# One core, a hybrid state-space / attention network: the state-space stage rebuilt

## What was changed

The input map is laid out by lag from 0 up, so that no table of reversed powers is made; powers above the fourth are no longer tabulated, and the upper half of the map is always made from the lower one, by VectorE alone for groups 16 to 31. B is loaded in long rows and turned by 32 TensorE transposes into PSUM. The sines of the table of phases come from one rounded product (turns per chunk times the chunk's number) and two ScalarE Sine passes, where five rounds of complex products built it. The skip term d * u is added to lag 0 of the strips by one TensorE product with diagonal blocks, where VectorE added it to y. ScalarE scales x's rows, VectorE did; GpSimd zeroes M, ScalarE did. Gelu reads the turned y at once. The first block of the GLU goes through pairs of k tiles for both token tiles. The order of the lists is changed with it. Cut to its core (tile declarations, semaphores and the smaller moves left out):

```diff
-                    eng.dma_start(M[GH * i:GH * (i + 1), part, c4, i:L, :, :],
+                    k = L - 1 - i
+                    eng.dma_start(M[GH * k:GH * (k + 1), part, c4, i:L, :, :],
...
+            pool.wait_ge(bb_ok, 1)
+            for k in range(8):
+                pool.memset(M[:, k // 4, k % 4, :, :, :].rearrange("p t x h -> p (t x h)"), 0.0).then_inc(m_zero, 1)
...
+            pe.wait_ge(bn_in, 32)
+            for c in range(2):
+                for h in range(GH):
+                    last = tr(PS[:, 6 + c, h * GI:(h + 1) * GI],
+                              BR[:, c, :, :].rearrange("g x (n h) -> g h (x n)", h=GH)[:, h, :], IDENT[0:GI, 0:GI])
+                last.then_inc(b_ps, 1)
...
+                pe.wait_ge(m_zero, 8)
+                for g2 in range(2):
+                    mm(PS[:, 6 + g2, :], M[0:32, 0, 0, 0, :, :].rearrange("p x h -> p (x h)"),
+                       M[0:32, 0, 0, 0:4, :, :].rearrange("p t x h -> p (t x h)"), start=True, stop=False)
+                pe.wait_ge(o_ok, (2, 4)[part])
+                for g2 in range(2):
+                    mm(PS[:, 6 + g2, :].rearrange("p (q t h) -> p q t h", q=4, t=L)[:, :, 0, :], IDENT[:, :],
+                       DD[:, part, 4 * g2:4 * g2 + 4, :], start=False, stop=False)
...
             for n in range(4):
                 ada(n)
             c_rows()
+            norm_0()
             ada(4)
-            norm_0()
             ada(5)
             r_round(0)
             r_round(1)
             ada(6)
             ada(7)
+            r_round(4)
+            r_round(5)
+            mod_columns(0)
             r_round(2)
             r_round(3)
-            mod_columns(0)
+            ada(8)
+            ada(9)
             mod_columns(1)
-            r_round(4)
-            r_round(5)
             r_round(6)
-            for n in range(8, 11):
-                ada(n)
+            r_round(7)
+            ada(10)
             shuffle_inputs()
             ada(11)
-            ada(12)
-            r_round(7)
-            ada(13)
-            ada(14)
             pe.wait_ge(rt_ok, 16)
             pe.wait_ge(u_ok, 4)
             state_inputs(0)
             state_inputs(1)
-            for n in range(15, 20):
+            for n in range(12, 16):
                 ada(n)
             strips(0)
-            mod_columns(3)
+            for n in range(16, 18):
+                ada(n)
             strips(1)
+            for n in range(18, 20):
+                ada(n)
             outputs(0)
-            pe.wait_ge(strip_ok, 4)
-            keep_warm(8, 7)
             outputs(1)
-            mod_columns(4)
-            keep_warm(9, 7)
+            keep_warm(4, 7)
...
-                    for tt in range(TT):
-                        for k in range(4):
-                            kt = 4 * half + k
-                            if n == 0 and tt == 0:
-                                pe.wait_ge(zl_ok, Y_ORDER.index(kt) + 1)
-                            last = mm3(PS[:, 2 * (n % 2) + tt, :], [z[:, kt, tt * P:(tt + 1) * P] for z in (AH, AL)],
-                                       [x[:, k, :] for x in w], kt == 0, kt == DT - 1)
-                        if tt == 1:
-                            last.then_inc(unit_used, 1)
-                        elif half == 1:
-                            last.then_inc(glu_mm, 1)
+                    for pair in range(2 if n == 0 else 1):
+                        ks = range(2 * pair, 2 * pair + 2) if n == 0 else range(4)
+                        if n == 0:
+                            pe.wait_ge(zl_ok, 4 * half + 2 * pair + 2)
+                        for tt in range(TT):
+                            if n == 0 and tt == 1:
+                                pe.wait_ge(yr_ok, 4)
+                            for k in ks:
+                                kt = 4 * half + k
+                                last = mm3(PS[:, 2 * (n % 2) + tt, :], [z[:, kt, tt * P:(tt + 1) * P] for z in (AH, AL)],
+                                           [x[:, k, :] for x in w], kt == 0, kt == DT - 1)
+                            if k == 3:
+                                if tt == 1:
+                                    last.then_inc(unit_used, 1)
+                                elif half == 1:
+                                    last.then_inc(glu_mm, 1)
...
-            zero_map(0)
-            zero_map(1)
             act.wait_ge(x_ld, 16)
-            act.wait_ge(const_ok, CONST["iota"])
             norm_stats(0, XN0, JUNK0)
+            act.wait_ge(at_ok, 3)
+            for tt in range(TT):
+                af(XN0[:, tt, :], XN0[:, tt, :], cp, scale=ST[:, 8 + tt:9 + tt]).then_inc(n_tok, 1)
...
-                act.wait_ge(yt_ok, 2 * n + 2)
-                link_(af(H32[:, dt:dt + 2, :], YT[:, dt:dt + 2, :], ACT.Gelu_apprx_tanh))
-                af(AH[:, dt:dt + 2, :], H32[:, dt:dt + 2, :], cp).then_inc(zh_ok, 1)
+                act.wait_ge(yr_ok, (1, 3, 2, 4)[n])
+                link_(af(H32[:, 2 * n:2 * n + 2, :].rearrange("p d (j t) -> p d j t", t=L),
+                         YR[:, 2 * n:2 * n + 2, :, :].rearrange("p d t j -> p d j t"), ACT.Gelu_apprx_tanh))
+                af(AH[:, 2 * n:2 * n + 2, :], H32[:, 2 * n:2 * n + 2, :], cp).then_inc(zh_ok, 1)
...
-            r_turned(0)
+            def o_turned(j):
+                act.wait_ge(u_ps, 1)
+                act.wait_ge(o_low, 4 + j + 1)
+                if j >= 2:
+                    act.wait_ge(o_ok, j - 1)
+                for k in range(8):
+                    gi = 8 * j + k
+                    for c in range(2):
+                        last = af(TD[:, j % 2, k, c, :], O[:, 1 - c, gi, 1:5, :].rearrange("p t h -> p (t h)"), cp,
+                                  scale=NEGI[:, 1 - c, gi, 3:4])
+                if j == 1:
+                    af(O[:, 0, :, 0, :], CT[:, 0, :, :], cp)
+                    last = af(O[:, 1, :, 0, :], CT[:, 1, :, :], cp, scale=-1.0)
+                last.then_inc(o_turn, 1)
...
+            wide(0)
+            r_turned(0)
             r_turned(1)
-            wide(0)
             for n in range(4):
                 rt_copy(n)
             wide(1)
-            for n in range(4, 8):
-                rt_copy(n)
-            zero_map(2)
-            for n in range(8, 12):
+            for n in range(4, 16):
                 rt_copy(n)
             act.wait_ge(mod_ok, 2)
             for dt in range(DT):
...
-            for n in range(12, 14):
-                rt_copy(n)
+            act.wait_ge(ang_ok, 3)
+            for c in range(2):
+                last = af(TAB[:, c, :, :].rearrange("p g j -> p (g j)"), TAB[:, c, :, :].rearrange("p g j -> p (g j)"),
+                          ACT.Sin, scale=2 * math.pi, **(dict(bias=HALFPI[:, :]) if c else {}))
+            last.then_inc(tab_ok, 1)
             act.wait_ge(u_ps, 1)
             for r in range(4):
...
-            for n in range(14, 16):
-                rt_copy(n)
-            zero_map(3)
+            o_turned(0)
             wide(2)
-            act.wait_ge(v_ps, 1)
-            for j in range(4):
...
-                if j == 1:
-                    wide(3)
-                if j == 2:
-                    strip_copies(0)
+            o_turned(1)
+            af(R8T[:, :, 1:], R8C[:, :].unsqueeze(2).broadcast_to([P, GI, NJ - 1]), cp)
+            af(R8T[:, :, 0], IDENT[:, 0:GI], cp, scale=0.0).then_inc(tab_ok, 1)
+            o_turned(2)
+            strip_copies(0)
+            wide(3)
+            o_turned(3)
...
-            for i, f in enumerate((1.0, 0.5, float(L), 1.0, float(L))):
-                last = ts_(sm(8 + i), sm(2), f, None, ALU.mult)
-            link_(last)
-            link_(reduce_angle(sm(3, 3), sm(8, 3), sm(26, 3), 0.0))
-            reduce_angle(sm(6, 2), sm(11, 2), sm(26, 2), 0.25).then_inc(ang_ok, 1)
-            for k in range(4):
-                last = ts_(TURN[:, 0, k, :], sm(2), float(2 * L << k), None, ALU.mult)
-            link_(last)
-            link_(reduce_angle(TURN[:, 1, 0:4, :], TURN[:, 0, 0:4, :], TURN[:, 2, 0:4, :], 0.0))
-            reduce_angle(TURN[:, 1, 4:8, :], TURN[:, 0, 0:4, :], TURN[:, 2, 0:4, :], 0.25).then_inc(ang_ok, 1)
+            link_(tt_(ANG[:, 0, 0, :], aim, sm(0), ALU.mult))
+            ts_(ANG[:, 0, 1, :], ANG[:, 0, 0, :], 0.5, None, ALU.mult)
+            link_(ts_(ANG[:, 0, 2, :], ANG[:, 0, 0, :], float(L), None, ALU.mult))
+            reduce_to_pi(ANG[:, 2, :, :], ANG[:, 0, :, :], ANG[:, 1, :, :]).then_inc(ang_ok, 1)
+            dve.wait_ge(ang_ok, 1)
+            stt(out=ANG[:, 1, 0, :], in0=ANG[:, 2, 0, :], scalar=-1.0, in1=ANG[:, 2, 0, :], op0=ALU.mult, op1=ALU.min).then_inc(ang_ok, 1)
+            ts_(TURNS[:, :], ANG[:, 2, 2, :], INV_2PI, None, ALU.mult)
...
-            for m in (2, 4):
-                y = [a.broadcast_to([P, GI, m]) for a in pw(m, m + 1)]
-                link_(cmul(pw(m + 1, 2 * m + 1), pw(1, m + 1), y, tmp(m)))
-            for t in range(L):
```

(183 more changed lines are left out.)

161 lines of the change are left out of this document (71 added, 90 removed).

## The program it belongs to

```python
def s5_mixer(u, a_re, a_im, log_dt, b_re, b_im, c_re, c_im, d, w_glu):
    dt = exp(log_dt)[:, None]
    mag = exp(a_re * dt)
    ab_re, ab_im = mag * cos(a_im * dt), mag * sin(a_im * dt)   # one step of the state
    den = a_re * a_re + a_im * a_im
    num_re, num_im = ab_re - 1.0, ab_im
    f_re = (num_re * a_re + num_im * a_im) / den
    f_im = (num_im * a_re - num_re * a_im) / den
    bb_re, bb_im = cmul(f_re[..., None], f_im[..., None], b_re, b_im)
    # h[t] = ab * h[t-1] + bb @ u[t] (complex), y[t] = Re(c @ h[t])
    ...
    y = y + d * u
    z = gelu(y)
    gl = z @ w_glu
    return gl[..., :1024] * sigmoid(gl[..., 1024:])

# layer 0; sh, sc, g come from c_act @ w_ada (the "ada" stream, 6 sections a layer)
h = s5_mixer(modulate(rms_norm(x, norm_g[0, 0]), sh1, sc1), ...)
x = x + g1 * rms_norm(h, norm_g[0, 1])
# then a dense SwiGLU; layer 1 is latent attention and 8 experts, top 2
```

## Where the time went without the edit

| | |
|---|---|
| time, median of 3 runs | 1033.37 us (1030.79 to 1036.36) |
| span of the profiled execution | 1030.0 us |
| busy, PE | 960.7 us (93%) |
| busy, DVE | 850.4 us (83%) |
| busy, ACT | 643.4 us (62%) |
| busy, POOL (GpSimd) | 55.8 us (5%) |
| HBM read | 291.06 MB |
| chain that ended last | PE 84%, DVE 11%, ACT 3%, issue 1%, DMA 1% |

### Its profile

The page is one execution under the profiler, slowest core; times in us unless marked ns, Lnnn a source line. Parts: engine busy times, 40 slices in busy tenths (PEclk is TensorE's granted clock), DMA queues, the critical chain, the costliest instruction groups (busy, mean ns, idle before and its releaser), DMA issues.

```text
span 1030.0 us, 16688 instructions
## 1 busy us (share of the span) xinstructions
PE 960.7 (93%) x6332; PEld 802.3 (78%) x6333; DVE 850.4 (83%) x1123; ACT 643.4 (62%) x820; POOL 55.8 (5%) x116
## 2 busy tenths in 40 slices
PE   2696799899999999989999999999999999999995
PEld 0474688899999979767888888888888888888884
DVE  7889975498778866986688998989899898998984
ACT  4665264544443435675677868678686786868762
POOL 4003300010000001001000000000000000000000
PEclk9887799999999999999999999999999999999998
DMA  9967793699979759511489999999999999999961
GB/s 259 391 261 205 158 326 120 243 338 352 310 279 315 274 185 376 205 44 62 134 328 377 332 402 315 385 368 325 395 315 386 356 339 387 327 383 352 351 238 63
DMA packets 134241, 297.64 MB, mean 289 GB/s; under 512 B 9493, under 2 KB 40842, under 8 KB 133914
## 3 DMA queue, kind: packets, MB, share of 16 engines
q1 hardware_dynamic: 126026, 282.92, 76.7%
q0 software_dynamic: 4080, 8.48, 2.9%
q10 hardware_dynamic: 4064, 5.26, 1.8%
HBM read 291.06 MB, written 3.16 MB: 286 GB/s over the span
## 4 chain that ended last, share of the span: by engine, by line
PE 84%; DVE 11%; ACT 3%; issue 1%; DMA 1%; ACTq 0%; SPq 0%; DVEq 0%
PE ps L647 25%; PE ps L649 24%; PE ps L648 24%; PE ps L1192 1%; PE ps L691 1%; PE ps L1034 1%; PE ps L724 1%; PE ps L731 1%; PE ps L1165 1%; PE ps L1166 1%; DVE s_out_map L1995 1%; PE ps L1143 1%; PE ps L738 1%; DMA mod_rows<-ada_wide 0%; DVE s_g L2060 0%
## 5 line engine op out<-in xcount | busy, mean ns | idle before, releaser
L2404 DVE TENSOR_TENSOR w_lo<-raw,w_hi 128x2048 fp32r<-128x2048 f32 x162 | 365.5, 2287 | 33.3 <-ACT w_hi L1664 33.3
L1664 ACT ACTIVATE w_hi<-raw 128x2048 fp32r<-128x2048 f32 x162 | 302.9, 1912 | 0.0
L647 PE MATMUL ps<-w_hi,xe_hi 128*128 128x512 f32 x448 | 177.4, 396 | 1.3 <-DVE xe_lo L2364 1.3
L649 PE MATMUL ps<-w_hi,xe_lo 128*128 128x512 f32 x448 | 175.3, 391 | 0.0
L648 PE MATMUL ps<-w_lo,xe_hi 128*128 128x512 f32 x448 | 174.7, 390 | 0.0
L1763 DVE TENSOR_TENSOR w_lo<-raw,w_hi 128x2048 fp32r<-128x2048 f32 (+3 forms) x59 | 131.4, 2248 | 26.9 <-ACT w_hi L1317 26.9
L1317 ACT ACTIVATE w_hi<-raw 128x2048 fp32r<-128x2048 f32 (+3 forms) x59 | 108.7, 1873 | 10.9 <-DMA raw<-in_mla_w_in 6.3
L647 PE MATMUL ps<-act_hi,w_hi 128*128 128x256 f32 x352 | 100.6, 286 | 1.9 <-DVE act_lo L1961 1.9
L649 PE MATMUL ps<-act_hi,w_lo 128*128 128x256 f32 x352 | 99.6, 283 | 0.0
L648 PE MATMUL ps<-act_lo,w_hi 128*128 128x256 f32 x352 | 99.6, 283 | 0.0
L647 PEld LDWEIGHTS ps<-w_hi,xe_hi 128*128 128x128 f32 x448 | 84.2, 188 | 18.3 <-issue 1.5
(11 more groups left out here) (457 smaller groups left out, 1612.8 us busy)
## 6 DMA issues: line engine op xcount, KB each, us to landing
raw<-in_moe_w_in SPq DMA_DIRECT2D x112, 1024.0 KB, 7.1
raw<-in_moe_w_out SPq DMA_DIRECT2D x56, 1024.0 KB, 8.5
raw<-in_w_ada SPq DMA_DIRECT2D x48, 1024.0 KB, 7.2
raw<-in_ffn_w_in SPq DMA_DIRECT2D x44, 512.0 KB, 6.6
raw<-in_ffn_w_out SPq DMA_DIRECT2D x11, 1024.0 KB, 7.3
raw<-in_ssm_w_glu SPq DMA_DIRECT2D x16, 512.0 KB, 6.5
raw<-in_mla_w_o SPq DMA_DIRECT2D x4, 1024.0 KB, 8.5
raw<-in_mla_w_uq SPq DMA_DIRECT2D x3, 768.0 KB, 7.7
```

The source lines that it names most:

```text
L647: mm(dst, st[0], mv[0], start=first, stop=False)
L649: return mm(dst, st[1], mv[0], start=False, stop=last)
L1664: af(HI[:, (V_MOE + m) % RING, :], RAW[:, (RAW_OF_W[V_MOE] + m) % RING, :], cp).then_inc(hi_done, 1)
L2404: tt_(LO[:, slot, :], RAW[:, (RAW_OF_W[V_MOE] + m) % RING, :], HI[:, slot, :].bitcast(F32), ALU.subtract)\
```

## Timing with the edit

Slower: a run takes 1.8% more time than it did.

| | before | after |
|---|---|---|
| time, median | 1033.62 us (1030.79 to 1036.36, 4 runs) | 1051.61 us (1050.06 to 1054.97, 4 runs) |
| ratio, 95% interval | | 1.0175 (1.015 to 1.020): slower |
| span of the profiled execution | 1030.0 us | 1049.9 us |
| first GLU product | 130.5 us | 148.7 us |
| up to it: VectorE busy / idle | 116.0 / 14.5 us | 97.2 / 51.5 us |

The whole loss lies ahead of the GLU: its first product comes 18.2 us later and the kernel ends 18.0 us later. VectorE was given less to do, and did less: it works 18.8 us less (116.0 - 97.2) before the GLU, yet it stands idle 37.0 us more (51.5 - 14.5). The question is what it waits for.

A forecast was written before the change was run, and what follows sets the result against it. The prediction took VectorE's list to bound the kernel up to the GLU's first product, and PE from then on. Its terms summed as 6 + 3 + 1.5 + 2 - 1.5 - 2 + 5 = 14 us, giving 1019 us, range 1011 to 1029.

The forecast's parts named there:

- VectorE's list as the bound: Up to the GLU's first product VectorE's list bounds the kernel, so removing passes from it should save time.
- ScalarE's turned halves in the output map: Output map: ScalarE's turned low halves will hold VectorE up; 2 us taken off the gain, ScalarE's other changes included.
- the denser stage waiting for the ada loads: Strongest way to end slower: denser stage waits for ada loads in PE's order; then 1039 us, slower given 0.03.
- 9 ahead of the last state: Ahead of the last state: 6 front, 3 phase table, 1.5 row scaling, 2 input map, less 1.5 skip blocks, 2 ScalarE.
- nearly all DVE: Chain of waits from 6.57 to 120.04 us: read as VectorE nearly throughout, with one stretch of PE between.
- the front of the stage: The part from 6.57 to 23.49 us: 16.9 us shrink to about 11, ScalarE's sines then in the way; 6 us gained.
- the phase table: Phase table and its copy, 67.91 to 77.28 us: 9.4 us become about 6 with six long passes; 3 us gained.
- its terms for passes: VectorE before the GLU: front 6 us, phase table 3, row scaling 1.5, input map perhaps 2; skip blocks add 1.5.
- the gap from the last state to the GLU: Last state to first GLU product: 10.8 us shrink to about 6, bound by last output products on PE; 5 us gained.
- reaches the end nearly whole: After the first GLU product PE ends last, so what the stage ends sooner should reach the kernel's end nearly whole.
- The rival of a colder PE: Whole kernel: a colder PE adds to the ways to end slower, then 1039 us; slower by over 0.5% given 0.03.

## Afterwards

### Why the prediction was wrong

1019 us was predicted, with 1011 to 1029 us as the range and 0.88 for faster; 1051.61 us was measured, a ratio of 1.0175 (1.015 to 1.020).

**The main cause of the outcome** is where three things were put in the engines' lists, not what is computed. The loads of C were moved behind ScalarE's sines (issued from 9.9 us instead of 2.2); ScalarE's copies of C and the first ada row were put ahead of the first turned halves; and PE's ada products 12 to 19 were moved behind the state inputs, between and behind the strips. With all three put back in the changed kernel it took 1029.06 us, 22.5 us less than the change and 3.7 us less than the kernel before. With the same three put on the kernel before, nothing else touched, it took 1054.26 us, 21.3 us more. One by one the shares depend on what else is put back. The ada products' place gave 10.7 us alone (1040.93) and 8.3 us on top of C's loads; the turned halves ahead of C's copies gave 6.5 us on top of the ada products and 9.1 us on top of the ada products and C's loads; C's loads gave 5.2 us alone (1046.43, loosely measured), 2.8 us on top of the ada products and 5.3 us on top of both others. So the ada products and the turned halves weigh most; the turned halves were not put back alone, and which of the two is larger is not settled.

**The step that failed** was the treatment of the changed order of the lists. The prediction counted VectorE's passes, took VectorE's list as the bound, and took off 2 us, for ScalarE's turned halves in the output map. The place of C's loads, of C's copies and of PE's ada products it put at nothing, without a reason. They cost some 22 us. It named the denser stage waiting for the ada loads as the way to end slower, at 1039 us, and gave slower 0.03; but up to 150 us PE's waits for those loads fell, from 15.4 to 6.1 us. What it waited for was C, and what waited for PE's ada products was the issue of later loads. The kernel before had 14.5 us of idle time on VectorE up to the GLU; the changed one has 51.5. VectorE works 18.8 us less and waits 37.0 us more, and 37.0 - 18.8 = 18.2 us is the delay of the first GLU product.

How each placement acts could have been worked out ahead of the run. C was turned at 28.9 us in the kernel before, right when it landed, with loads issued from 2.2 us and a DMA share of 0.91 in the first 25 us. To issue its last load 7.8 us later (11.7 us against 3.9) meant to turn it about as much later (8.7 us, at 37.6), and everything behind it in PE's list, x's transposes and the ada products 4 and on, with it; ScalarE's copies of C, now ahead of the turned halves, carried the same wait to VectorE (17.16 us). PE's list again decided when ada 14 to 17 freed their buffers, so when SyncE could issue the GLU loads (99.7 us instead of 68.5) and, behind them in its own list, its blocks of the chunk map. Those landed beside 4 MB of weights in 10.1 us at the median and 13.0 us at most; with the ada products back in place it was 5.1 and 6.9 us.

**What the placements do not explain.** With all three put back the gain is 3.7 us, and 14 were predicted: 9 ahead of the last state and 5 in the gap from it to the GLU. Measured in that kernel, 1.4 us come ahead of the last state (118.6 us against 120.0) and 3.7 us in the gap. What of this was misread is seen in the chain of waits before, which the prediction took to be "nearly all DVE" from 6.57 to 120.04 us, with one stretch of PE. The 30 us from 36.61 to 66.91 are something else (three of its pieces):

```profile
36.61 3.93 ACT s_rblk_turned L1426 x16
...
46.21 5.11 DMA mod_rows<-ada_wide
...
52.82 5.34 PE ps L724 x24
```

There, but for 0.4 us, ScalarE, PE and a DMA are what ends last; VectorE is busy beside them but is not on the chain, so passes cut from its list ahead of this need not come out behind it. Two waits are also seen in the kernel with all three put back: 4.8 us for ScalarE's first exponential, behind the issue of C's loads, and 12.1 us for its turned halves in the output map. What each of the three is worth was not tried; the cause of this part of the miss, some 10 us, stays open.

**Point by point, the rest:**

- That the front of the stage would take about 6 us less: it took 8.3 us less, B's product starting at 15.15 us instead of 23.49. Right in kind, too small. But in every kernel with C's loads put first only 3.1 us of it are left (20.4).
- That the phase table would take about 3 us less: 4.7 us less (5.9 instead of 10.5). The 9.4 us that the prediction read for the old table leave out its first round.
- That VectorE's own work would shrink by some 11 to 13 us up to the GLU (its terms for passes): it shrank by 18.8. The cuts were not overrated; what they were worth was.
- That the gap from the last state to the GLU would shrink by 5 us: in the changed kernel it did not (134.3 to 148.7, 14.4 us), as the chunk map came late and PE did the second half's products after it. With the three placements put back it is 6.8 us (118.6 to 125.4) against 10.5 before, 3.7 us less. The mechanism was there, hidden, and somewhat oversized.
- That ScalarE would hold VectorE by about 2 us in the output map: even with everything put back, VectorE waits 12.1 us there for ScalarE's turned halves, 9.6 of it in one wait, since they stand behind the strips' copies in ScalarE's list. This term was too small (the kernel before waited 0.7 us there, the changed one 14.3). That it is what separates 1029 from the 1019 predicted was not tried.
- That what happens ahead of the GLU reaches the end nearly whole: right for the loss. 18.2 us at the first GLU product, 18.0 us at the end, and the window from 225 to 250 us is full on PE in both kernels. Of the 5.1 us gained at the GLU with all three placements put back, 3.7 us reach the end.
- The rival of a colder PE: the mean granted clock up to the GLU did fall, from 0.83 to 0.76. The loss does not need it: the kernel before with the three placements lost 21.3 us at 0.84 in its first 150 us, and the changed kernel with all three put back was the fastest of all at 0.84 up to its GLU. Over the whole run the changed kernel's three other executions had 0.970 to 0.973, as the kernel before has (0.967 to 0.979), and took 1050.06 to 1054.97 us. How much the lower clock of the profiled execution adds within the stage was not separated.

The Trainium skill, page "Perfetto Trace Analysis", section "Tensor Engine Instruction (MATMUL, LD_WEIGHTS)", says that ScalarE, VectorE and GpSimd execute strictly in the order of their instructions, and that PE reorders only to a limited degree. The traces agree: no turned half overtook the copies of C in the 14.19 us that ScalarE stood at them, and no ada product overtook C on PE in 15.18 us.

### What to carry to other kernels

When a diff cuts one engine's work and also reorders the others' lists, cost the order first: take each load and each product that moved, find what stands behind it in its own list and who waits for that, and follow it to the bound engine. Here four loads of 128 KB, issued 8 us later beside a stream that fills the DMA, were worth 5.3 us, as much as eight VectorE passes of 0.68 us. And count what the repair costs: their early issue took 5.2 us from the front of the stage. And products that seem to be mere filler decide when buffers come free, and so when the next loads, and whatever stands behind them in the issuing list, begin.

### What the runs showed of the hardware that had not been expected

- Issuing a load is not always short. The last of C's four loads held ScalarE for 4.6 us in the changed kernel (issued at 11.7 us), for 6.0 us with C's loads put first (at 5.1 us) and for 5.3 us in the kernel before with the three placements (at 17.4 us); in the kernel before each of the four took 0.5 to 0.6 us (2.2 to 3.9 us). In the third of these B's loads go through GpSimd's queue, as in the kernel before, so B's loads ahead of C on ScalarE's queue are not needed for it. It was the fourth load each time; why was not tried.
- C's loads took up to 24.9, 27.8, 25.9 and 25.3 us to land when issued from 2.2, 3.2, 9.9 and 15.8 us: beside the stream of 1 MB loads these 512 KB in rows of 256 bytes were slow whenever they were issued. So a later issue moved the landing about as much (8.7 us for 7.8, 13.8 us for 13.5).
- The same blocks of the chunk map (8 to 64 KB each, from SBUF to SBUF) landed in 5.1 us at the median where the GLU loads had all been issued by 98.0 us, ahead of the first block at 102.8, and in 10.1 us where 4 MB of them were issued from 99.7 to 113.3 us, across the blocks' own issues.
- VectorE's passes can take far longer beside GpSimd's zeroing. In the changed kernel four passes for the input map from 22.33 us on took 3.1 to 4.1 us each, where the same passes took 0.4 to 0.6 us with C's loads put first, and VectorE went on at 26.44 us, when GpSimd's zeroing ended (19.02 us and 7.35 us long). It cost nothing here, as VectorE then waited until 45.67 us. With the same overlap, in the kernel with the turned halves and the ada products put back, the passes took 0.4 to 0.6 us; what decides is open.
